# The last tile's first four output units, seven eighths of each computed ahead of the last head's turned output

## What was changed

The first four `R` units of the last tile are made in two pieces. Their first seven matmuls (blocks 0 to 6) stand in the program at steps N+1 to N+4, ahead of the last `OT`, and write to the four banks of `psA`; the eighth (block 7, the last head) follows at the units' former places. The last four units use the banks of `psA` too, one each, each once DVE has evicted the unit before it there. The `OTL` load of the last tile takes seven blocks and no longer waits for the last `OT`. DVE writes the last `OT` from `psC` into block 7 of `OTL`; its store to `ot` and the load of it are gone.

```diff
--- before.py
+++ after.py
@@ -57,6 +57,7 @@
         self.p = self.h = self.c = self.i = self.q = self.n = self.row = 0
         self.visit = None
         self.late = 0
+        self.tail = None
         self.idx = self.done = None
         for k, v in kw.items():
             self.__setattr__(k, v)
@@ -224,7 +225,9 @@
                     if u.kind in ('KA', 'VA', 'QA'):
                         u.late = 8
             segs.append((ph, p, h, t, local, units))
-    tail = [Unit('OT', parts=1, p=1, h=3, c=3)] + row(1, 4)
+    tail = [Unit('OT', parts=1, p=1, h=3, c=3, tail=0)] + row(1, 4)
+    for k, u in enumerate(tail[1:]):
+        u.tail = k
     return segs, tail
 
 
@@ -255,14 +258,16 @@
             P.turns.append(s0)
     P.n = len(steps)
     filler += [[] for _ in range(TAIL)]
+
     for k, u in enumerate(tail):
-        filler[P.n + 9 + 2 * k] = [(u, 0, 8)]
+        filler[P.n + 9 + 2 * k] = [(u, 7, 8)] if 1 <= k <= 4 else [(u, 0, 8)]
+    for k, u in enumerate(tail[1:5]):
+        filler[P.n + 1 + k] = [(u, 0, 7)]
     for k, pieces in enumerate(filler):
         for u, lo, hi in pieces:
-            if lo == 0:
+            if hi == 8:
                 u.idx = len(P.units)
                 P.units.append(u)
-            if hi == 8:
                 u.done = k
     return P
 
@@ -443,8 +448,11 @@
     T.os, T.rows = [], []
     for u in P.units:
         if u.kind in ('OT', 'WT'):
-            u.os = len(T.os)
-            T.os.append(u)
+            if u.tail is None:
+                u.os = len(T.os)
+                T.os.append(u)
+            else:
+                T.last_ot = u
             u.fc = 4 + u.h if u.kind == 'OT' else u.i
             u.tile = u.c if u.p == 0 else 8 + u.c
         elif u.kind == 'R':
@@ -465,7 +473,7 @@
         if not T.tiles or T.tiles[-1].tile != a.tile:
             o = Plan()
             o.tile, o.first, o.parts = a.tile, a, [u for u in T.os if u.tile == a.tile]
-            assert len(o.parts) == 8
+            assert len(o.parts) == (8 if a.tail is None else 7)
             T.tiles.append(o)
         a.otl = b.otl = len(T.tiles)
         T.tiles[-1].end = b
@@ -1014,8 +1022,9 @@
                         if i:
                             W.wait_ge('fl', T.tiles[i - 1].end.idx + 1)
                         W.wait_ge('fold', 8 * (o.first.wx.count))
-                        sp.dma_start(out=dap(OTL, 0, [[4096, 128], [512, 8], [1, 512]]),
-                                     in_=dap(ot_d, o.tile * 8 * 128 * 512, [[512, 128], [128 * 512, 8], [1, 512]])).then_inc(S['otl'], 16)
+                        parts = len(o.parts)
+                        sp.dma_start(out=dap(OTL, 0, [[4096, 128], [512, parts], [1, 512]]),
+                                     in_=dap(ot_d, o.tile * 8 * 128 * 512, [[512, 128], [128 * 512, parts], [1, 512]])).then_inc(S['otl'], 16)
                     elif what == 'zl':
                         r, u = task[1], task[2]
                         W.wait_ge('ew', 8)
@@ -1166,8 +1175,15 @@
 
                 kd = u.kind
                 half = range(lo, hi)
+                out = psC[:]
+                if kd == 'R' and u.tail is not None:
+                    out = psA[:, u.tail % 4 * 512:u.tail % 4 * 512 + 512]
+                    W.wait_ge('xb', N)
+                    W.wait_ge('fe', u.idx - 3 if u.tail >= 4 else 0)
+                    W.wait_ge('fe', T.last_ot.idx + 1 if hi == 8 else 0)
+                elif lo == 0:
+                    W.wait_ge('fe', u.idx)
                 if lo == 0:
-                    W.wait_ge('fe', u.idx)
                     if u.visit is not None:
                         v = T.visits[u.vis]
                         W.wait_ge('ul%d' % v.slot, 16 * v.loads)
@@ -1217,7 +1233,7 @@
                                            in_=OAg[:, qb * 512 + u.i * 128:qb * 512 + (u.i + 1) * 128], identity=identb[:])
                 else:
                     for fc in half:
-                        ins = pe.matmul(out=psC[:], lhsT=OTL[:, fc * 512 + u.q * 128:fc * 512 + (u.q + 1) * 128],
+                        ins = pe.matmul(out=out, lhsT=OTL[:, fc * 512 + u.q * 128:fc * 512 + (u.q + 1) * 128],
                                         rhs=WX[:, fc * 1024 + u.n * 512:fc * 1024 + (u.n + 1) * 512], start=(fc == 0), stop=(fc == 7))
                 if hi == 8:
                     ins.then_inc(S['fl'], 1)
@@ -1342,17 +1358,23 @@
                     dve.tensor_copy(out=dap(LV, u.pos * 132, [[LRING * 132, 128], [66, 2 * u.n], [1, 64]]),
                                     in_=dap(psC, 0, [[512, 128], [64, 2 * u.n], [1, 64]])).then_inc(S['fe'], 1)
                 elif kd in ('OT', 'WT'):
-                    W.wait_ge('os%d' % (u.os % 3), 16 * (u.os // 3))
+                    if u.tail is None:
+                        out = OS[u.os % 3][:]
+                        W.wait_ge('os%d' % (u.os % 3), 16 * (u.os // 3))
+                    else:
+                        out = OTL[:, 7 * 512:8 * 512]
+                        W.wait_ge('fl', T.tiles[-2].end.idx + 1)
                     W.wait_ge('fe', u.g_idx)
                     scalar = subw4[:, 0:1] if kd == 'OT' else 0.5
                     gate = GT[u.gi % 3][:] if kd == 'OT' else SGa[:, u.i * 512:(u.i + 1) * 512]
-                    dve.scalar_tensor_tensor(out=OS[u.os % 3][:], in0=psC_b[:, 0:512], scalar=scalar, in1=gate,
+                    dve.scalar_tensor_tensor(out=out, in0=psC_b[:, 0:512], scalar=scalar, in1=gate,
                                              op0=ALU.mult, op1=ALU.mult).then_inc(S['fe'], 1)
                 else:
                     z, r = Z[u.row % 3], u.row % 3
                     W.wait_ge('zl%d' % r, 16 * (u.row // 3 + 1))
                     half = z[:, u.n * 512:(u.n + 1) * 512]
-                    dve.scalar_tensor_tensor(out=half, in0=half, scalar=ALPHA, in1=psC[:], op0=ALU.mult, op1=ALU.add).then_inc(S['fe'], 1)
+                    add = psC[:] if u.tail is None else psA[:, u.tail % 4 * 512:u.tail % 4 * 512 + 512]
+                    dve.scalar_tensor_tensor(out=half, in0=half, scalar=ALPHA, in1=add, op0=ALU.mult, op1=ALU.add).then_inc(S['fe'], 1)
                     W.wait_ge('fe', u.idx + 1)
                     mark(dve.bn_stats(out=bnst[:, u.n * 6:u.n * 6 + 6], in_=half))
                     if u.n == 1:
```

## What the kernel has to compute

```python
def hybrid_layer(x, c, w_in, w_out, ...):
    shift, scale, gate = jnp.split(jax.nn.silu(c) @ w_ada + b_ada, 3, axis=-1)
    u = x * (1.0 + scale[:, None]) + shift[:, None]
    qa, ka, va, ga, qb, kb, vb, gb = jnp.split(u @ w_in, SPLIT_OFFSETS, axis=-1)
    oa = window_gqa(qa, ka, va, sink, rel_bias) * jax.nn.silu(ga)      # 8 heads of 64, window 128
    ob = diff_attention(qb, kb, vb, ...) * jax.nn.silu(gb)             # 4 heads of 128, all keys, rms-normed
    h = jnp.concatenate([oa, ob], axis=-1) @ w_out                     # 1024 x 1024
    return layer_norm(ALPHA * x + gate[:, None] * h, ln_g, ln_b)
```

## Baseline

| | |
|---|---|
| time, median of 3 runs | 2947.81 us (2947.11 to 3197.91) |
| the profiled execution, its time and its span | 2950.22 us, 2948.7 us (core 5) |
| spans of the eight cores | 2924.8 to 2948.7 us |
| granted clock, means of the cores | 0.986 to 0.990 |
| PE, ACT, DVE busy, share of the span | 93%, 77%, 41% |
| 2900 to 2910, PE busy and granted clock | 0.59 us of 10, 0.50 |
| DVE `Z` + unit (L1355), last tile's first two | at 2919.27 and 2922.11 |
| the same, third and fourth | at 2925.22 and 2928.05 |
| DVE on one unit: L1355, then L1357 | 0.69 and 0.69 us, 0.1 us apart |
| previous tile's last store (`ys<-sb_ZA`) issued | 2901.89 |
| DVE's last operation | 2944.36, 1.28 us |

### One profiled run, no edit

One profiled execution on the slowest core, in us unless ns is written; L12 is line 12 of the kernel. 1 busy time (PEld: TensorE's weight loads), 2 busy tenths in 40 slices (PEclk: granted clock), 3 DMA queues, 4 the chain that ended last, 5 costly groups with the idle time before them and its releaser, 6 DMA issues.

```text
span 2948.7 us, 76596 instructions; the slowest of 8 cores (2924.8 to 2948.7 us)
## 1 busy us (share of the span) xinstructions
PE 2747.2 (93%) x30160; PEld 1715.0 (58%) x30160; DVE 1207.0 (41%) x2416; ACT 2257.0 (77%) x2435; POOL 285.2 (10%) x336
## 2 busy tenths in 40 slices
PE   6889999999999999999999999998999999999995
PEld 1555665555555666566665666665666655565552
DVE  0324444445353444534445442454122443242445
ACT  1578888888888888887877788776877788878881
POOL 3100010000110001210011110102000000020001
PEclk9999999999999999999999999999999999999998
DMA  9985353233544333433353333436232221141223
GB/s 235 199 155 131 112 106 105 84 83 103 109 109 112 94 94 79 134 129 99 118 157 124 117 103 128 131 125 166 81 119 62 96 72 68 56 167 60 75 74 109
DMA packets 178308, 330.47 MB, mean 112 GB/s; under 512 B 108836, under 2 KB 134820, under 8 KB 155816
## 3 DMA queue, kind: packets, MB, share of 16 engines
q1 hardware_dynamic: 135848, 286.76, 30.0%
q0 software_dynamic: 42112, 38.81, 9.9%
HBM read 284.63 MB, written 79.70 MB: 124 GB/s over the span
## 4 chain that ended last, share of the span: by engine, by line
PE 72%; ACT 8%; issue 7%; DMA 7%; DVE 4%; SPq 1%; POOL 0%; ACTq 0%; DVEq 0%; POOLq 0%
PE ps_psB L1160 28%; PE ps_psA L1123 16%; PE ps_psC L1191 9%; PE ps_psC L1200 6%; PE ps_psC L1220 5%; ACT sb_PT L1264 5%; PE ps_psC L734 4%; DMA sb_XC<-xp 2%; ACT sb_PT L1262 2%; DMA xsb<-xs 1%; DMA sb_WX<-w_in 1%; DMA sb_WA<-w_ada 1%; PE ps_psB L1146 1%; DMA utp<-sb_WA 1%; PE ps_psC L1207 1%
## 5 line engine op out<-in xcount | busy, mean ns | idle before, releaser
L1262 ACT ACTIVATE sb_PT<-ps_psA 128x1024 bf16<-128x1024 f32 x832 | 851.8, 1024 | 371.9 <-PE ps_psA L1123 365.0
L1160 PE MATMUL ps_psB<-sb_VA,sb_PT 128*128 128x129 bf16 x16384 | 1113.2, 221 | 4.5 <-DVE sb_PT L1392 2.2
L1160 PEld LDWEIGHTS ps_psB<-sb_VA,sb_PT 128*128 128x128 bf16 x16384 | 941.4, 98 | 289.5 <-issue 274.8
L1264 ACT ACTIVATE sb_PT<-ps_psA 128x1024 bf16<-128x1024 f32 x832 | 849.0, 1020 | 0.0
L1123 PE MATMUL ps_psA<-sb_QT,sb_KT 64*128 64x512 bf16 x4096 | 687.8, 383 | 54.5 <-ACT sb_PT L1264 42.6
L1123 PEld LDWEIGHTS ps_psA<-sb_QT,sb_KT 64*128 64x128 bf16 x4096 | 205.3, 93 | 483.9 <-issue 429.3
L1200 PE MATMUL ps_psC<-sb_UR,sb_WX 128*128 128x512 bf16 (+1 forms) x880 | 234.1, 380 | 15.1 <-DMA sb_WX<-w_in 9.0
L1220 PE MATMUL ps_psC<-sb_WX,sb_OTL 128*128 128x512 bf16 x768 | 196.2, 382 | 18.2 <-DVE sb_ZA L1355 8.8
L1191 PE MATMUL ps_psC<-sb_UR,sb_Wqg 128*128 128x512 bf16 x752 | 194.7, 383 | 8.6 <-DVE sb_SGa L1338 6.2
L1191 PE MATMUL ps_psC<-sb_UR,sb_Wkv 128*128 128x512 bf16 x704 | 181.2, 381 | 22.4 <-DVE sb_GT L1338 11.2
L1262 ACT ACTIVATE sb_PT<-ps_psA,sb_cdiff 128x1024 bf16<-128x1024 f32 x128 | 142.6, 1114 | 73.4 <-PE ps_psA L1123 72.8
(11 more groups left out here) (132 smaller groups left out, 2158.7 us busy)
## 6 DMA issues: line engine op xcount, KB each, us to landing
sb_UR<-uts SPq DMA_DIRECT2D x89, 1024.0 KB, 4.9
sb_UR<-utp SPq DMA_DIRECT2D x47, 1024.0 KB, 6.0
xsb<-xs POOLq DMA_DIRECT2D x16, 1024.0 KB, 10.0
uts<-sb_XBF SPq DMA_DIRECT2D x16, 1024.0 KB, 9.2
sb_ZA<-xp SPq DMA_DIRECT2D x32, 512.0 KB, 6.1
yp<-sb_ZA SPq DMA_DIRECT2D x32, 512.0 KB, 3.0
sb_WA<-w_ada SPq DMA_DIRECT2D x8, 1536.0 KB, 17.2
ot<-sb_OS SPq DMA_DIRECT2D x96, 128.0 KB, 2.0
```

The source lines that it names most:

```text
L1160: ins = pe.matmul(out=psB[:, o:o + 129], lhsT=PT[n % 2][:, c0:c0 + 128], rhs=VA[:, pos * 130:pos * 130 + 129], start=(st.first and x == 0 ...
L1262: act.activation(out=PT[n % 2][:, 0:1024], in_=psA[:, 0:1024], func=AF.Exp, bias=bias).then_inc(S['xa'], 1)
L1264: act.activation(out=PT[n % 2][:, 1024:2048], in_=psA[:, 1024:2048], func=AF.Exp, bias=bias).then_inc(S['xb'], 1)
```

## On the chip

New time over old: 0.9972, so close to no change.

The changed kernel takes 2940.16 us (median of 10 runs, 2937.89 to 3236.18), the kernel before 2948.04 us (median of 10 runs). The ratio is 0.9972 with a 95% interval of 0.9961 to 0.9982: 8.2 us less, between 5.3 and 11.5. Some runs of both kernels are over 3% longer because the chip granted one die a lower clock; the ratio leaves them out.

The account below looks back on a forecast made before the run. The prediction took a single chain of waits to bound the kernel's end. It took 9.2 us at DVE's first unit plus 1.25 at the second, 10.4 in all, off 2947.8: forecast 2937.4 us, range 2934.5 to 2940.5.

Parts of the forecast that it names:

- both transfers leave the chain: At the kernel's end, the last head's turned output no longer goes to DRAM and back before the last tile's units start.
- 9.2 us at DVE's first unit: Last tile: DVE would take the first output unit near 2910.1 instead of 2919.27, 9.2 us sooner.
- 1.25 us at the second: Last tile: with four banks DVE would not wait for the second unit, taken 2.84 us after the first before; 1.25 us.
- the load would be issued behind the previous tile's last unit and take 5.5 us: Load of seven blocks: issued near 2894.3, after the unit ending at 2894.04, taking the old load's 5.51 us, to 2899.9.
- the prediction's slower case: Load queued behind the previous tile's last store (leaving at 2901.9), all 28 matmuls at half clock (12 us): kernel 2948.8 us.
- about 10 of the 28 early matmuls: Last tile's early matmuls: about 10 at 0.43 us and 18 at 0.217, 8.1 us in all, ending at 2908.0.
- the 4.2 us read from one core of the kernel before: Clock recovery in the last tile: the full PE clock would return some 4.2 us after work resumed.
- the turned output waits 1.6 us behind them: Last head's output, ready to be turned at 2906.44, would wait 1.6 us for the early matmuls to end at 2908.0.
- nothing later: Rows after the second unit: they go at DVE's own pace and the last store stays, so no further saving.

## Afterwards

### Why the prediction held, and where its steps were off

The change makes the last tile's first four output units up to their last matmul before the last head's output is there, lets the units use four PSUM banks, and lets DVE write the turned output straight into its place, so that the other seven blocks can be loaded early. The main cause of the measured 8.2 us (5.3 to 11.5) is the last of these: the store of 128 KB to DRAM and the reload of the whole 1024 KB no longer stand between the last head and the last tile. The tail, from DVE's copies of the last head's sums out of PSUM to the end of DVE's last operation, took 50.7 us before and 39.9 with the whole change (means of eight cores). With the direct way and the early load of seven blocks alone it took 43.2: 7.5 of 10.8 us. Four banks beside them add 1.8 us and the four early units only 1.5. The shares depend on the order in which the parts are counted: with everything but the direct way, the last block still going by DRAM, the tail was 44.0 us, so the direct way on top of the rest is worth 4.1 us. Counted alike it is worth more than all the rest together: 7.5 against 6.7 us alone, 4.1 against 3.3 on top of the other.

- **That both transfers leave the chain, for 9.2 us at DVE's first unit and 1.25 us at the second, 10.4 us in all, a kernel of 2937.4 us.** The mechanism was right. On the average core the tail lost 10.8 us, but in other parts: 8.5 us up to the first unit and 2.3 us behind it. That the sum comes so near is luck, as an error of 0.7 us one way met one of 1.1 us the other way. The measured kernel took 2940.16 us, 2.8 above the forecast and only 0.3 inside the end of its range, 2934.5 to 2940.5.
- **That the load would be issued behind the previous tile's last unit and take 5.5 us, as the old one.** The issue was right: 2893.18, 0.3 us behind the unit, and 7.6 us ahead of the previous tile's last store, which in the prediction's slower case would have gone first. The length was a mis-sized term. It was taken from one core; the eight took 5.7 to 8.6 us, and 8.55 on the slowest. That is 3.0 us of the 3.4 by which that core's first unit came later than forecast (17.7 us after the copies instead of 14.25). The kernel before already showed the spread, 5.4 to 7.8 us over its cores.
- **That about 10 of the 28 early matmuls (seven of each of four units) run at half clock, 8.1 us in all.** 8.74 us on the slowest core, 7.5 to 9.1 over the eight, mean 8.4. On the slowest core the clock came back 5.2 us after work resumed, instead of the 4.2 us read from one core of the kernel before.
- **That the turned output waits 1.6 us behind them.** The mechanism was right and is shown: with 14 early matmuls instead of 28, PE turned the last head's output 10.6 us after the copies on five cores, at once when it was ready, and the tail was 2.6 us shorter. The size was too small for most cores: 1.2 to 5.1 us, since it takes up whatever the load is late.
- **That DVE would save 1.25 us at the second unit and nothing later.** On the slowest cores it saved 1.43 there, and 0.5 more at an idle ahead of a row's last operation, which the prediction had put at nothing. On two cores of the kernel before the second unit had run at half clock as well and cost another 1.7 us, so that the mean saving is 2.3.
- **Why 8 us and not 10.8.** The time is that of the slowest core. In both profiled executions this was the core whose tail starts last; the starts were up to 24 us apart before and 13 after. Before, that core had a tail of 49.8 us, shorter than the mean of 50.7; with the change it was also the one with the latest load, and had the longest tail, 42.1 us against a mean of 39.9. That makes 7.7 us; the other 1.1 of the 8.8 us between the two profiled executions lie ahead of the tail, where the work is the same. The early matmuls tie the tail to the load, which is not alike on the cores: with no unit begun early the tail spreads by 1.2 us over the cores, with the change by 3.9, and by 1.8 in its profiled run on another chip. There the ratio was 0.9962 (0.9948 to 0.9975), 11 us. That the pick of the core explains the difference is argued from one profiled run of each kernel and not shown; the two intervals overlap.

What makes a load late stays open. With a 512 KB store taken from in front of it the loads were 1 us shorter on the average, a difference of the size of their scatter, and still took 4.5 to 7.3 us. Of the late loads looked at, several crawled at first and one all but stopped in its sixth us; other cores' traffic was not varied.

A transfer of one block instead of eight still costs over a third of the time: on the slowest core of the kernel that sent the last block by DRAM, 128 KB took 1.97 us to load and 1.72 us to store, against 5.51 us for the 1024 KB load of the kernel before, and its mean tail was 4.1 us longer than the one without the two transfers. The Trainium skill ("DMA: Bandwidth & Descriptors", the section on the anatomy of one DMA) gives a fixed cost of about 2.0 us for a transfer issued on GpSimd's path, whatever its size, and a part that grows with the bytes; an estimate from that page's fit is 2.3 us for 128 KB. The traces, on SyncE's queue, agree that a small transfer keeps a large fixed part, but on that core they show less than the page's fixed cost alone, and the measurement decides.

### What to carry to other kernels

Look first for what can be left out of a chain at the end: a result that one engine has in PSUM and another needs in SBUF doesn't have to go by DRAM because its seven siblings did. Work that is moved ahead of a late operand on an in-order engine delays that operand when its own input is late; begin only as many pieces as end before the operand is ready even when the input is late; here two units did better than four. Read a DMA's length on every core before it becomes a term of the sum: the time is the slowest core's. And take a part out of a change both alone and with the rest in place before giving it a share: the same direct way was worth 7.5 us in one order and 4.1 in the other.

### What the runs showed of the hardware

How soon the granted clock comes back after an idle stretch differs much between cores, and more where the work has gaps. In the kernel before, core 3 began its units at 2908.92, with PE idle 1 us between the first two (window, length, PE busy, granted clock, DMA share, GB/s):

```profile
2908.90:2910.90 2.00, 1.98 (x5) 0.50 0.14 55
2910.90:2912.90 2.00, 1.59 (x4) 0.50 0.00 0
2912.90:2914.90 2.00, 1.39 (x4) 0.50 0.00 0
2914.90:2916.90 2.00, 2.00 (x6) 0.50 0.00 0
2916.90:2918.90 2.00, 1.05 (x6) 0.86 0.00 0
```

It stayed at the lower level of 1.2 GHz for 8.5 us; on core 5 of the same run it was back after 4.2 us. With 28 matmuls in a row it was back after 2.7 to 5.9 us on the eight cores of the changed kernel. Two variants of the changed kernel without early units differ in the banks alone, and so in such gaps: both begin their units 12.3 us after the copies to `OA`. With four banks PE ran on without a gap, and the clock was back 3.1 to 5.6 us later on all eight cores. With one bank PE idled 1 us after each unit; the clock was back after 2.9 to 3.7 us on four cores, about the end of the first unit, and after 8.2, 8.6, 12.4 and 12.4 us on the other four. Core 3 with one bank (its units began at 2893.87):

```profile
2893.90:2905.90 12.00, 10.03 (x23) 0.50 0.03 11
2905.90:2907.90 2.00, 0.99 (x4) 0.91 0.00 0
```

Each unit at the lower level took 3.57 us instead of 1.89. The other observation is how differently one load goes on two cores of the same run. Core 3 and core 2 of the changed kernel, each from 1 to 4 us after its copies to `OA` began (columns PE, weight load, DVE, ACT, POOL, clock, DMA share, GB/s):

```profile
2895.71:2896.71 1.00, 0.00 (x0) 0.00 (x0) 0.79 (x5) 0.00 (x0) 0.16 (x1) 1.00 0.67 41
2896.71:2897.71 1.00, 0.00 (x0) 0.00 (x0) 1.00 (x2) 0.00 (x0) 0.00 (x0) 0.54 0.62 51
2897.71:2898.71 1.00, 0.00 (x0) 0.00 (x0) 0.90 (x2) 0.00 (x0) 0.00 (x0) 0.50 0.83 274
```

```profile
2887.48:2888.48 1.00, 0.00 (x0) 0.00 (x0) 0.79 (x5) 0.00 (x0) 0.17 (x1) 1.00 0.95 315
2888.48:2889.48 1.00, 0.00 (x0) 0.00 (x0) 1.00 (x2) 0.00 (x0) 0.00 (x0) 1.00 1.05 359
2889.48:2890.48 1.00, 0.00 (x0) 0.00 (x0) 0.90 (x2) 0.00 (x0) 0.00 (x0) 0.87 0.48 164
```

On core 3 the DMA engines are over half busy and move 41 and 51 GB/s for 2 us; on core 2 the same load moves 315 and 359.
